# A hybrid decoder layer on eight cores: half of x also loaded by channel, small attention work moved to GpSimd, and other moves of order

**Profiler page.** How to read it: one execution, slowest core, us unless ns; L and a number is a source line. 1 busy time by engine, 2 the same in 40 slices (tenths; PEclk the granted TensorE clock), 3 DMA queues, 4 the chain that set the end, 5 groups by cost and what they waited for, 6 DMA issues and landing times.

```text
span 1319.8 us, 20771 instructions; the slowest of 8 cores (1312.3 to 1319.8 us)
## 1 busy us (share of the span) xinstructions
PE 1008.6 (76%) x6004; PEld 504.9 (38%) x6004; DVE 910.8 (69%) x1427; ACT 659.4 (50%) x1318; POOL 326.5 (25%) x251
## 2 busy tenths in 40 slices
PE   3689999777787422323159986999999999789997
PEld 1355554344444211211013443554444444334443
DVE  3565789789887489788444994888888888822322
ACT  4686342677688445542453554655555555511111
POOL 1414454333300100000011002455545554400000
PEclk9999999689799856556579997999999999989999
DMA  8954232111112032034530653222222223132322
GB/s 244 280 166 120 78 97 76 48 49 49 49 57 73 17 50 54 11 64 112 148 93 1 239 208 129 111 97 97 96 97 96 96 103 115 40 112 96 124 100 96
DMA packets 46415, 131.65 MB, mean 100 GB/s; under 512 B 13832, under 2 KB 18312, under 8 KB 43088
## 3 DMA queue, kind: packets, MB, share of 16 engines
q1 hardware_dynamic: 45568, 127.96, 31.0%
q0 software_dynamic: 736, 2.36, 0.6%
HBM read 107.67 MB, written 20.99 MB: 97 GB/s over the span
## 4 chain that ended last, share of the span: by engine, by line
PE 37%; DVE 37%; issue 12%; DMA 6%; ACT 6%; DVEq 2%; SPq 1%; POOL 0%; ACTq 0%; POOLq 0%
PE psum L769 12%; DVE accg L1371 10%; DVE accv L1371 10%; PE psum L562 6%; PE psum L529 5%; DMA xt<-xw 3%; PE psum L727 3%; DVE mx L1041 2%; PE psum L759 2%; ACT pbf L804 1%; DMA gs<-Zp 1%; ACT hnb L783 1%; DVE hnb L993 1%; ACT hnT L797 1%; PE psum L518 1%
## 5 line engine op out<-in xcount | busy, mean ns | idle before, releaser
L759 PE MATMUL psum<-hn2T,wub 128*128 128x412 bf16 (+1 forms) x1760 | 336.4, 338 | 13.6 <-POOL wub L1444 9.7
L759 PEld LDWEIGHTS psum<-hn2T,wub 128*128 128x128 bf16 x1760 | 160.4, 97 | 189.5 <-issue 82.3
L1371 DVE SCALAR_TENSOR_TENSOR accg<-psum,cw_s,accg 128x410 f32<-128x410 f32 (+1 forms) x220 | 141.8, 645 | 46.3 <-DVE accv L1371 18.0
L1371 DVE SCALAR_TENSOR_TENSOR accv<-psum,cw_s,accv 128x410 f32<-128x410 f32 (+1 forms) x220 | 141.8, 645 | 32.6 <-DVE accg L1371 19.2
L769 PE MATMUL psum<-wdb,actT 128*128 128x512 bf16 x704 | 154.0, 382 | 12.6 <-POOL actT L1460 12.6
L1460 POOL TENSOR_TENSOR actT<-accg,accv 128x410 bf16<-128x410 f32 (+1 forms) x110 | 116.1, 1056 | 170.9 <-DVE accv L1371 163.7
L529 PE MATMUL psum<-winu,hnT 128*128 128x512 bf16 x512 | 131.1, 402 | 21.3 <-ACT hnT L797 19.6
L963 ACT ACTIVATE accg<-accg 128x410 f32<-128x410 f32 (+1 forms) x110 | 60.0, 545 | 146.2 <-DVE accg L1371 146.0
L769 PEld LDWEIGHTS psum<-wdb,actT 128*128 128x128 bf16 x704 | 69.3, 99 | 97.3 <-issue 15.5
L797 ACT ACTIVATE hnT<-psum 128x1024 bf16<-128x1024 bf16 x64 | 65.3, 1020 | 80.2 <-PE psum L518 80.2
L783 ACT ACTIVATE hnb<-xt 128x1024 bf16<-128x1024 f32 x64 | 68.1, 1064 | 35.9 <-DMA xt<-xw 35.8
(11 more groups left out here) (223 smaller groups left out, 1644.3 us busy)
## 6 DMA issues: line engine op xcount, KB each, us to landing
xt<-xw SPq DMA_DIRECT2D x64, 512.0 KB, 3.7
wus<-wup SPq DMA_DIRECT2D x22, 1024.0 KB, 5.8
wds<-wdown SPq DMA_DIRECT2D x22, 512.0 KB, 3.6
xr<-xo SPq DMA_DIRECT2D x16, 512.0 KB, 3.8
hs<-xr SPq DMA_DIRECT2D x16, 512.0 KB, 2.6
hr<-hs SPq DMA_DIRECT2D x16, 512.0 KB, 4.0
out<-ob SPq DMA_DIRECT2D x16, 512.0 KB, 2.9
wst<-win SPq DMA_DIRECT2D x15, 512.0 KB, 8.3
```

The source lines that it names most:

```text
L759: ins = e.matmul(ps[(2 * k + gv) % 8][:, 0:n + 2], wub[fc % 2][:, dc, gv * 128:(gv + 1) * 128], hn2T[:, dc, t0:t0 + n + 2], start=(dc == 0 ...
L1371: e.scalar_tensor_tensor(a, ps[(2 * k + gv) % 8][:, 1 - i:n + 1 - i], cw3[:, ch, 1 - i:2 - i], a, ALU.mult, ALU.add).then_inc(*up("tap", ( ...
```

**Starting point.**

| what | us |
|---|---|
| median of 3 runs | 1319.82 (1318.36 to 1334.47) |
| the profiled execution | 1321.35 |
| its span on the slowest core (core 3) | 1319.8 |
| spans of the eight cores | 1312.3 to 1319.8 |
| TensorE, VectorE, ScalarE, GpSimd busy | 1008.6, 910.8, 659.4, 326.5 |

**Task.**

```python
hn = rms_norm(h, ln1_g)
q, k, v, u = split(hn @ w_in + b_in)           # 512, 128, 128, 512 columns
attn = sliding_window_gqa(rotary(q), rotary(k), v, sinks)   # window 128, 8 heads
y = gelu(s5_ssm(u, ...))                       # complex diagonal state space, 32 groups
ssm = y * sigmoid(y @ w_glu + b_glu)
h = h + concat(rms_norm(attn), rms_norm(ssm)) @ w_out
up = causal_conv3(rms_norm(h, ln2_g) @ w_up) + conv_b       # 2 x 2816 columns
h = h + (silu(gate) * val) @ w_down
out = rms_norm(h, lnf_g)
```

**Modification.**

- Tiles 32 to 63 (`XT` = 32) are loaded twice: as before, for the root, and a second time by channel (`xc`, two buffers), as they lie in a new input. GpSimd casts the second copy to bf16 (`xcb`, four buffers in the space of `hnT0`), TensorE uses it without turning, and `u_out` multiplies by the root. Their scaling, turn and copy are gone.
- In attention, GpSimd takes from VectorE the addition `esk`, the sum of the denominators and the scaling by the norm's root. VectorE's `heads` come behind the copies of the probabilities.
- cs1 and cs2 are loaded in attention. Input products of the scan are issued two pairs ahead, and `earlier_inputs` ahead of the third pair's outputs. More of the gating weights' loads are issued ahead of the last pairs. The last copy to bf16 is split by tokens between ScalarE and VectorE. The sigmoid's table is loaded at the end of the stage.
- Squares of the gating are added in pairs on GpSimd, in four buffers, so that there are 10 products with ones in place of 20.
- The first up weights have buffers of their own (`wus0`, `wub0`), loaded at the end of the scan and cast behind the gating; product 0 stands ahead of the last two turns of tiles.
- The taps go gate, value, gate, value. The down-projection uses banks 4 to 7, and waits only where its last chunk is read.

```diff
 # order(): attention
-            if i >= NA:
+            if NA <= i < NA + 17:
                 yield "u", i - 1
...
-            if 0 < i < NA:
+            if 0 < i < NA or i >= NA + 17:
                 yield "u", i - 1
+            if NA <= i < NA + 17:
+                yield "scores", i - NA
...
-            h = hnT[h_buf(t // 8)]
             for dc in range(8):
-                ins = e.matmul(ps[u_bank(t)], h[:, dc, t % 8, :], winu[:, dc, :], start=(dc == 0), stop=(dc == 7))
+                h = hnT[h_buf(t // 8)][:, dc, t % 8, :] if t < XT else xcb[t % 4][:, dc, :]
+                ins = e.matmul(ps[u_bank(t)], h, winu[:, dc, :], start=(dc == 0), stop=(dc == 7))
...
             inputs(4 * k)
+            inputs(4 * k + 1)
             for q in range(4 * k, 4 * k + 4):
-                if q % 4 < 3:
-                    inputs(q + 1)
-                elif k < 3:
+                if q % 4 < 2:
+                    inputs(q + 2)
+                elif q % 4 == 2 and k < 3:
                     earlier_inputs(k + 1)
                 outputs(q)
...
-        for k in range(22):
+        for k in range(24):
             if k < 20:
                 glu(k)
-            if k >= 2:
-                square_sum(k - 2)
+            if k >= 4 and k % 2 == 0:
+                square_sum(k // 2 - 2)
...
+            if n == 17:
+
+                e.wait_ge(*at("hn2T", 4))
+                product_up(0)
             if n >= 2:
                 turn_rows(n - 2)
...
-                if n >= 2:
-                    e.wait_ge(*at("fin", (n - 2, hf)))
+                b = 4 + n % 2 * 2 + hf
+
+                e.wait_ge(*at("fin", (n - 2, hf)) if n >= 2 else at("tap", (5 * NFC - 4 + n, hf, 1)))
                 for f in range(NFC):
-                    ins = e.matmul(ps[(n % 2) * 2 + hf], actT[:, f, n * 128:(n + 1) * 128], wdb[:, f, hf * 512:(hf + 1) * 512], start=(f == 0), stop=(f == NFC - 1))
+                    if f == NFC - 1 and hf == 0:
+                        if n == 0:
+                            e.wait_ge(*at("wd", f))
+                        e.wait_ge(*at("act_out", 5 * f + (128 * n + 127) // 410))
+                    ins = e.matmul(ps[b], actT[:, f, n * 128:(n + 1) * 128], wdb[:, f, hf * 512:(hf + 1) * 512], start=(f == 0), stop=(f == NFC - 1))
...
 # ScalarE: gating weights of the last round
+            if k == 3:
+                for i in range(3):
+                    gate_weights(i)
...
-                    for i in range(3 * (q - 12), min(10, 3 * (q - 12) + 3)):
+                    for i in ((3, 4, 5), (6, 7), (8,), (9,))[q - 12]:
                         gate_weights(i)
-        by_tokens(e, 3, 0, 96)
+        half_by_tokens()
+
+        e.activation(gs[0][:, 0:2], scalars, AF.Sigmoid).then_inc(*up("warm", "sigmoid"))
...
 # VectorE: u_out
+            e.wait_ge(*at("rstd", t))
+            e.scalar_tensor_tensor(dst, acc, sst[t % 3][:, 1:2], b, ALU.mult, ALU.add).then_inc(*up("u_out", t))
...
 # VectorE: taps
+        for k in range(5 * NFC):
             for i in range(2):
-                e.scalar_tensor_tensor(a, ps[(2 * k + gv) % 8][:, 1 - i:n + 1 - i], cw3[:, ch, 1 - i:2 - i], a, ALU.mult, ALU.add).then_inc(*up("tap", (k, gv, i)))
-                e.wait_ge(*at("tap", (k, gv, i)))
-        for k in range(5 * NFC):
-            for gv in range(2):
-                taps(k, gv)
+                for gv in range(2):
+                    tap(k, gv, i)
...
 # GpSimd, by the steps of PLAN
+            if step == "early" and 0 <= n - 4 < 17:
+                e.wait_ge(*at("att_rstd", n - 4))
+                if n > 4:
+                    e.wait_ge(*at("att_tp", n - 5))
+                e.tensor_scalar(attb, att, arstd, None, ALU.mult).then_inc(*up("att_hn", n - 4))
+            if step == "early" and 0 <= n - 2 < 17:
+                i = n % 2
+                e.wait_ge(*at("esk_exp", n - 2))
+                if n - 2 >= 2:
+                    e.wait_ge(*at("att", n - 4))
+                e.tensor_tensor(rden[i], rsum[i], esk[i], ALU.add).then_inc(*up("den", n - 2))
+            if step == "tile" and n >= XT:
+                e.wait_ge(*at(f"xc_in{n % 2}", n))
+                e.wait_ge(*(buffer_free() if n < XT + 4 else at("u_acc", n - 4)))
+                e.tensor_copy(xcb[n % 4], xc[n % 2].rearrange("p (c t) -> p c t", c=8)).then_inc(*up("xcb", n))
+            if step == "max":
+                e.wait_ge(*at("neg", n))
+                if n >= 2:
+                    e.wait_ge(*at("den", n - 2))
+                e.tensor_tensor(esk[n % 2], sinkb, negm, ALU.add).then_inc(*up("esk", n))
...
+            if k % 2:
+                e.wait_ge(*at("gsq", k))
+                a, b = (sq2[(k - 1 + i) % 4][:, 0:8 * nb] for i in range(2))
+                e.tensor_tensor(a, a, b, ALU.add).then_inc(*up("gsum", k // 2))
...
 # SP
+        def cload(t):
+            if t < XT + 2:
+                e.wait_ge(*buffer_free())
+            else:
+                e.wait_ge(*at("xcb", t - 2))
+            e.dma_start(out=xc[t % 2], in_=xc_d[8 * WIN[t // 8] + t % 8]).then_inc(*up(f"xc_in{t % 2}", t, 16))
...
         e.wait_ge(*at("rot", (11, 1)))
-        for i in range(3):
+        for i in range(6):
             gate_weights(i)
...
-            for i in range(3 * (q - 11), min(10, 3 * (q - 11) + 3)):
+            for i in ((6, 7, 8), (9,), (), ())[q - 12]:
                 gate_weights(i)
+        e.dma_start(out=wus0.rearrange("p c n -> p (c n)"), in_=wup_d[0]).then_inc(*up("wu_in", 0, 16))
```

More of the change, by code:

```diff
@@ L73 @@
 NA = 40
+XT = 32
 WIN = (4, 5, 6, 7, 3, 2, 1, 0)
@@ L229, in build_program @@
         (t.rearrange("p g c -> p (g c)"), d) for t, d in [(bs1, bs1_d), (bs2, bs2_d)]]
+    top[0] = R_A + 2048
+    xc = [f32(f"xc{i}", 1024) for i in range(2)]
+    xcb = [bf(f"xcb{i}", 1024).rearrange("p (c t) -> p c t", c=8) for i in range(4)]
+    assert top[0] <= R_A + 2048 + 4096
     top[0] = R_T
@@ L292, in build_program @@
     wglub = bf("wglub", 4 * 512).rearrange("p (c n) -> p c n", c=4)
-    sq2 = [f32("sq20", 416)]
+    sq2 = [f32(f"sq2{i}", 416) for i in range(2)]
     top[0] = R_T + 4096
     wstD.append(f32("wstD2", 1024))
-    sq2.append(f32("sq21", 416))
+    sq2 += [f32(f"sq2{i}", 416) for i in range(2, 4)]
+    assert top[0] <= R_T + 6144
     top[0] = R_K
@@ L449, in build_program @@
     for step, n in PLAN:
-        if step == "tile":
+        if step == "tile" and n < XT:
             tp_user.append(("hnT", n))
@@ L754, in pe @@
                 e.wait_ge(*at("wu", fc))
+            wgt = wub[fc % 2] if fc else wub0
             for gv in range(2):
@@ L1307, in dve @@
             y_out(4 * k + 3)
-        by_tokens(e, 3, 96, 128)
+        for i in range(4):
+            e.wait_ge(*at(f"y_in{i}", 12 + i))
+        e.tensor_copy(ybq[3][:, 1024:8 * NJ].rearrange("p (j t) -> p j t", t=8), by_token(z3)[:, 128:NJ, :]).then_inc(*up("y_bf1", "last"))
         for s in PH_C:
@@ L1449, in pool @@
         weight_up(0)
+        for s in PH_D:
+            e.wait_ge(*end(s))
         weight_up(1)
```

171 lines of the change are left out of this document (91 added, 80 removed).

**After the run.** Change in run time: -6.0%.

The changed kernel takes 1245.3 us where the kernel before takes 1321.2 (medians of the last comparison; ratio 0.943, interval 0.941 to 0.944). The first comparison had given 0.940 (0.929 to 0.950), with 1244.9 us. Executions in which the cores of one die showed a lower granted clock than the others and took some per cent longer are left out of these medians. The change is 5.7% faster, but the forecast was 1214, 31 us less.

The account below looks back on a forecast made before the run. It took the kernel as a chain of stages with different limits: VectorE pacing up-projection, scan and attention, TensorE the down-projection. Its terms sum to -106.1 us from 1321.35, giving 1215.2, or 1214 against the median; range 1180 to 1250.

Parts of the forecast that it names:

- Up and down, -59.1: Up- and down-projection: reordered taps -35.3, down-projection start -12.6, first weights ahead -8.4, product 0 ahead -2.8 us.
- The rival that the taps don't gain: Up-projection: the wait on an own result stays and products stay at 3.13 us; whole 1249 us, chance 0.06.
- the rival by the clock: Up and down: TensorE run partly at the lower clock, giving no gain or 1347 us; chance 0.03.
- Scan, -18: Scan stage: VectorE's waits for input products fall by 14.2 us and for output products by 3.8.
- End of the scan, -13: Last scan output to gating product: the way through GELU, DRAM and back shortens by 13 us, at worst 0.
- the "clean" path: End of the scan: GELU, write, read, copy and handing over with nothing in the way, 9.6 us against 26.1.
- return through DRAM stays: End of the scan: four weight loads hold up the last GELUs and writes as before; whole 1227 us, chance 0.08.
- Tail, -5, with -3 for cs: Seven tiles after attention lose turn and copy, -5 us; cs1 and cs2 loaded ahead in attention, -3.
- Ahead of attention, 0: Tiles 32 to 39 lose work but their loads and casts queue; counted nothing, bounds -5 and +5 us.
- Attention, -12: 17 attention steps: VectorE relieved of 2.66 us each, waits for GpSimd give part back, -0.7 per step.
- the two rivals: Attention: whole relief, -45 us, whole 1181, chance 0.15; or GpSimd becomes the chain, +27, whole 1253, chance 0.12.
- Gating, +4: Gating's 20 products: GpSimd's additions and VectorE's products exclude one another, +4 us, between -7 and +7.6.

Follow-up runs that it names:

- e5_taps_in_turn: Changed kernel with the up-projection's taps back to gate, gate, value, value; up and down 488.9 us instead of 457.0, ratio 0.967.
- e3_writes_together: Changed kernel with the scan's last three writes ahead of their reads, output-weight casts later, sigmoid table not waited for; scan's end 16.8 us, ratio 0.937.
- e2_six_roots: Changed kernel with six places for the roots of the norms instead of three; tail 41.6 us instead of 50.5, ratio 0.935.
- e6_all_turned: Changed kernel with all 64 tiles turned as before and none loaded by channel; attention 165.5 us, ratio 0.941.
- e1_sums_first: Changed kernel with GpSimd adding the denominators ahead of scaling the attention rows; attention 150.0 us, ratio 0.934.
- e4_squares_on_pe: Changed kernel with all 20 gating sums of squares back on TensorE, without GpSimd's additions; gating 43.1 us instead of 47.4, ratio 0.938.
- g4_f1_spread_product_first: Changed kernel with four mending edits and two x loads issued earlier, plus GpSimd's weight product before scaling and cast in twelve attention steps; attention 158.8 us, ratio 0.930.

**Why the prediction was right or wrong.**

The measured 1245 us lie just inside the range of 1180 to 1250, but above the 1190 to 1240 in which the forecast was to run by itself.

**Up and down, -59.1: right**, -57.3. For the taps the cause is shown (e5_taps_in_turn, 31.9 us); the other 25.4 us rest on the rows, in which the gaps are gone. The rival that the taps don't gain fell. So did the rival by the clock: the granted clock was 0.99 and 1.00 in these stages.

**Scan, -18: right in kind, -14.0.** The two waits of the earlier trace rows, 15.4 and 4.3 us, fell to 1.7 each in the changed kernel (core 4), 16.3 us less where 18 were taken. The stage lost less, mostly since its first instruction took the 2.8 us more that are shown above.

**End of the scan, -13: wrong, the largest miss, -3.1.** The failed step is the "clean" path, which priced the last result's own GELU, write and read, and left out that SP's queue is in order: write, landing and read of results 13 and 14 stand ahead of it. That the first write lay at 634.10, eleven microseconds before the last output, should have been read as one of a series. The rival "return through DRAM stays" came nearer by its number, but only half by its reason: the loads and casts no longer held the last GELU much, and the write stayed late behind SP's own series. With that mended the stretch takes 16.8 us, not 9.6 (e3_writes_together, -5.6, order and casts together).

**Tail, -5, with -3 for cs: wrong, +1.2.** Two steps failed. For the -5, the step missed a wait that the change adds: ScalarE's square behind `u_out`. The gain itself was there (e2_six_roots, -8.9). For the -3, the wait of 5.63 us was taken as one that its engine could gain by, but the instruction behind it ends 3.79 us after the start of GpSimd's memset either way, so nothing was gained.

**Ahead of attention, 0: +4.0**, inside the bound of 5. Without the loads by channel it is gone (e6_all_turned), and the start goes with the table's wait from core to core.

**Attention, -12: right by its sum, -10.9, not by its terms, so by luck.** The scaling was 1.56 us, not 0.8, and the reciprocal waited 31.7 us in 14 steps of the stage (core 4), 2.3 each, not 1.6. The relief was too large as well: the addition of 8 columns was taken at 1.91 us in each of 17 steps, but in the kernel before it took 1.9 in ten of them and 0.2 to 0.4 in the rest, 1.20 on average. The sum held since only part of the wait was on the chain (e1_sums_first: 6.9 us in these steps). The relief itself is shown from both sides: undone singly, the loads by channel cost 8.6 us here and the norms on GpSimd 4.7. Of the two rivals neither came, not -45 and not +27.

**Gating, +4: right by its number, +2.2, by luck.** That the additions cost time is shown (e4_squares_on_pe: without them -4.3), and VectorE's products do lengthen beside them. But the prediction had the cost in the pace of the 20 products, which take 33.8 us from first to last against 33.6 before. The cost lay behind the last product, 11.1 us to the output projection against 8.0, in the last addition and in the lower clock of the row's turn, which were in no term; the first product, 2.4 us after the stage's start instead of 3.6, gave 1.2 back.

So the miss of 31 us is 10 at the scan's end, 9 in the tail, and 4 each in the scan and ahead of attention, with 2.8 of the scan's belonging to cs. The rest are pieces of under 2.

**What to carry to other kernels.**

Ask of every step that is taken out what its result's buffer now waits for: a root that used to die after one scaling lived until the product was evacuated, and three places for it cost 9 us. Price a return through DRAM by the queue that issues it, write by write, not by the last result's own way. On an engine that serves another one, small results that somebody waits for go ahead of long ones that nobody needs yet; but a long one that frees a buffer is needed (g4_f1_spread_product_first, 10.6 us). And before a wait is counted as a gain, look whether the instruction behind it ends any earlier without it.

**What the runs showed of the hardware.**

GpSimd's scaling of 512 columns by a number per partition took 1.56 us, in all 17 steps of attention; its cast of 1024 columns took 1.04. The same engine's addition of 8 columns took 0.20 us where VectorE's took 1.91 beside GpSimd's product.

VectorE's square of two operands in SBUF took 2.38 us instead of 0.70 when it started 0.1 us behind GpSimd's product of two operands in SBUF, as shown above. A VectorE scaling of 512 columns took 3.48 us when it started 0.3 us behind GpSimd's memset of 3.51, and 0.64 when it started 3.16 behind one.

34 matmuls of one column took 7.1 us at a granted clock of 0.50 and 3.8 at 1.00.
